# Convolution taps of four channel tiles as split float32r products, and the convolution's norm in halves

## The chip, the cores and the metric

One Trainium2 chip; the kernel runs on one core of it. The metric is the device time of one execution in microseconds (us), the median of several. Engines are named as in the profile: PE (TensorE's matmuls), PEld (its weight loads), DVE (VectorE), ACT (ScalarE), POOL (GpSimd), SP (SyncE, which issues the loads).

## The reference, cut to what matters

Four layers over 512 tokens of 1024 channels, in float32. Layers 0 and 3 have the convolution mixer:

```python
def mixer_conformer_conv(x, w_pw1, b_pw1, w_dw, b_dw, ln_g, ln_b, w_pw2):
    h = x @ w_pw1 + b_pw1
    a, g = jnp.split(h, 2, axis=-1)
    h = a * jax.nn.sigmoid(g)
    h = causal_depthwise_conv(h, w_dw) + b_dw      # 31 taps along the tokens
    h = jax.nn.silu(layer_norm(h, ln_g, ln_b))
    return h @ w_pw2
```

Layer 1 has a spatial gating unit and layer 2 a short convolution of 3 taps. In each layer, after the mixer: `x = layer_norm(ALPHA * x + h)`, then a gated feed-forward of width 2816 with a second `layer_norm(ALPHA * x + ...)`, then a gated embedding is added. That makes eight norms of the residual stream (four behind `mixer_out`, four behind `ffn_out`) and two inside the convolution mixers.

## The kernel before

Activations lie transposed: a tile is 128 channels x 512 tokens, and x is eight tiles. PE multiplies in float32r: every operand is split into a high part (rounded) and a low part (the rest), and a product is three matmuls, high weights x low data, low weights x high data, high x high. Weights come in units of 128x1024 words (two 128-row blocks of 512 columns) in a ring of six slots: SP loads a unit when PE has freed its slot, ACT casts it to the high part (`split`, L879), DVE subtracts to get the low part (`weight_lo`, L1158), PE uses it. A group is 512 output columns, a unit holds two of its rows of tiles; a stage has several groups, and PE accumulates a group in one half of the eight PSUM banks (`take_half` waits until the readers of the group two before are done).

Each engine runs one order written out by hand, with semaphore waits; nothing in it is reordered. What ACT and DVE do for coming units (`split_to`, `lo_to`) stands in that order between the work of the stages.

**The stage `conv_in`** (layers 0 and 3) has four groups of four units (units 0 to 15). A group gives two tiles of `a` and two of `g`; ACT takes the sigmoid (L1036), DVE multiplies (`gated_input`, L1469) into `conv_x`, which has 30 zero columns ahead of the tokens. Of the eight channel tiles, DVE convolves tiles 0 to 3 with all 31 taps, one multiply-add instruction a tap (`convolve`, L1461), and between them it makes the low part of one more unit every three taps. Of tiles 4 to 7 PE does 20 taps each, in float32, as products with diagonal matrices which ACT writes, 20 behind each group's sigmoids (`diag`, L1041); DVE does the other 11. Then comes the norm of all eight tiles over the channels: a mean of tiles 0 to 3 is taken off first (`centre`), PE sums over the partitions (`stats`), DVE and ACT apply the result tile by tile for all 512 tokens.

**The stage `mixer_out`** has two groups of four units in layers 0, 2 and 3. PE does the first one over all tokens and the second one in token halves (h=0, then h=1), so that the norm of half 0 runs while PE works on half 1. For each half DVE does `last_enter`/`half_centre`/`half_first_sums` for the first group's four tiles and `half_evict`/`half_sums_of` for the second group's; PE sums over partitions in `stats_half`, and ACT and DVE apply it. For h=1 `stats_half` sums the last four tiles on PE, one float32 matmul each (L682). The next stage (`ffn_in`) starts with `first_groups`: four units of its first group for h=0, two units (AHEAD) of the second for h=0, then h=1. PE does `stats_half` for h=1 within the third unit of the first of these.

`ffn_out` and `ple_gate` hand over in the same way.

Of the kernel before, what the change touches and what calls it, by code (L numbers as in the profile page):

```python
# [5 lines left out]
ALU = mybir.AluOpType  # L6
# [13 lines left out]
TAPS_PE = 20  # L20
# [43 lines left out]
class Stage:  # L64
# [4 lines left out]
    def __init__(self, kind, layer, k_tiles):  # L69
        self.kind, self.layer, self.k_tiles = kind, layer, k_tiles  # L70
        self.groups = []
        self.src0 = self.gate0 = self.prod0 = self.norm = self.out0 = self.stats_g = None


def plan():
# [3 lines left out]
    at = {"unit": 0, "g": 0, "mark": 0, "norm": 0, "x": DT, "gate": 0, "prod": 0, "halves": 0}  # L79
# [29 lines left out]
    def norm(s):  # L109

        s.norm, s.stats_g = at["norm"], at["g"]
        at["norm"] += 1
        freed[at["g"]] = ("var_ready", at["norm"])
        at["g"] += 1
        write(s)

    def norm_halves(s):

        s.norm = at["halves"]
        at["halves"] += 1  # L120

# [4 lines left out]
    for layer in range(DEPTH):  # L126
        width = DT
        if layer % 3 == 0:
            s = stage("conv_in", layer, DT, 4)
            s.taps_g = at["g"]  # L130
            freed[at["g"]] = ("z_ready", 5 * at["norm"] + 5)
            at["g"] += 1
            norm(s)
# [36 lines left out]
def trunk(nc, ins, out):  # L170
# [6 lines left out]
    with ctx:  # L177
# [73 lines left out]
        def half_bank(s, h, i):  # L251

            return bank(s.groups[-1].g + 1 - h, 2 * h + i)
# [9 lines left out]
        def norm_lo(s, m):  # L263

            return (a_lo, m) if s.kind == "mixer_out" else gate_lo(m)
# [23 lines left out]
        DIAG_A = 2 * DT * SEQ // (TILES * P)  # L289
        DIAG_H = CONV_AT // SEQ + -(-DT * CW // SEQ)  # L290
        assert TAPS_PE - DIAG_A <= SEQ // P and DIAG_H + TILES <= HL

        def diag(i, k):

            at = (i * DIAG_A + k) * P
            return a_f32[:, at:at + P] if k < DIAG_A else tiles(h_f32, DIAG_H + i)[:, (k - DIAG_A) * P:(k - DIAG_A + 1) * P]
# [21 lines left out]
        def sem(name):  # L318
# [18 lines left out]
        sums_ready = sem("sums_ready")  # L337
# [18 lines left out]
        stats_done = sem("stats_done")  # L356
        mean_saved = sem("mean_saved")
        var_ready = sem("var_ready")
        std_ready = sem("std_ready")
        norm_ready = sem("norm_ready")  # L360
        affine_ready = sem("affine_ready")
        diag_ready = sem("diag_ready")
        taps_done = sem("taps_done")
# [38 lines left out]
                   "var_ready": var_ready, "rowsum_saved": rowsum_saved, "uf_ready": uf_ready}  # L402
# [134 lines left out]
        def _(pe):  # L537
# [101 lines left out]
            def centre(s):  # L639

                pe.wait_ge(ysum_ready, s.norm + 1)
                take_half(s.stats_g)

                pe.matmul(bank(s.stats_g, 0), ones_r[:, :], ysum[:, :], start=True, stop=True).then_inc(centre_done, 1)

            def stats(s):


                n = s.norm
                sum_z, sum_sq = bank(s.stats_g, 1), bank(s.stats_g, 2)
                z7 = tiles(h_f32, CONV_Y + DT - 1)
                pe.wait_ge(sums_ready, 2 * n + 1)
                pe.matmul(sum_z, ones[:, :], tiles(tmp, 5), start=True, stop=False)
                pe.wait_ge(z_ready, 5 * n + 5)
                pe.matmul(sum_z, ones[:, :], z7, start=False, stop=True).then_inc(stats_done, 1)
                pe.wait_ge(sq_ready, 5 * n + 5)
                pe.matmul(sum_sq, ones[:, :], tiles(tmp, 3), start=True, stop=False)
                pe.wait_ge(sums_ready, 2 * n + 2)  # L660
                pe.matmul(sum_sq, ones[:, :], tiles(tmp, 4), start=False, stop=True).then_inc(stats_done, 1)
# [9 lines left out]
            def stats_half(s, h):  # L671

                sum_z, sum_sq = hcol(half_bank(s, h, 0), 0), hcol(half_bank(s, h, 1), 0)
                if h == 0:
                    pe.wait_ge(half_sums, 3 * s.norm + 1)
                else:
                    pe.wait_ge(first_summed, 2 * s.norm + 2)
                    pe.wait_ge(z_pair, 4 * s.norm + 2 * h + 1)
                last = pe.matmul(sum_z, ones[:, :], hcol(tiles(tmp, 5), h), start=True, stop=(h == 0))
# [3 lines left out]
                last.then_inc(half_stats, 1)  # L683
                pe.wait_ge(half_sums, 3 * s.norm + h + 2)
                pe.matmul(sum_sq, ones[:, :], hcol(tiles(tmp, 4), h), start=True, stop=True).then_inc(half_stats, 1)
# [12 lines left out]
            def half_by_k(s, grp, ku, h, normed=None, between=None):  # L698

                slot = (grp.unit + ku) % RING  # L700
                for a in range(UK):
                    k = ku * UK + a
                    hi, lo = source(s, k)
                    if normed is not None:
                        pe.wait_ge(half_hi, DT * (2 * normed.norm + h) + k + 1)
# [3 lines left out]
                    if normed is not None:  # L709
                        pe.wait_ge(half_lo, TILES * (2 * normed.norm + h) + k // 2 + 1)  # L710
# [6 lines left out]
            def half_by_tile(s, grp, ku, h, signal, normed=None):  # L717

                slot = (grp.unit + ku) % RING
                if normed is not None:  # L720
                    pe.wait_ge(half_hi, DT * (2 * normed.norm + h) + (ku + 1) * UK)
                    pe.wait_ge(half_lo, TILES * (2 * normed.norm + h) + ku + 1)
# [32 lines left out]

            def first_groups(s, grp, second, normed):
# [50 lines left out]
            for s in stages:  # L807
                for grp in s.groups:
                    if s.kind in ("ffn_in", "ple_gate") and grp.index < 2:
                        if grp.index == 0:  # L810
                            first_groups(s, grp, s.groups[1], stages[stages.index(s) - 1])
                        continue
                    take_half(grp.g)
# [19 lines left out]
                if s.kind == "conv_in":  # L833

                    take_half(s.taps_g)
                    for i in range(TILES):
                        pe.wait_ge(prod_ready, s.prod0 + 3 + i // 2)
                        pe.wait_ge(diag_ready, TILES * (s.layer // 3) + i + 1)
                        for k in range(TAPS_PE):
                            last = pe.matmul(bank(s.taps_g, i), diag(i, k), conv_x[:, TILES + i, k:k + SEQ],  # L840
                                             start=(k == 0), stop=(k == TAPS_PE - 1))
                        last.then_inc(taps_done, 1)
                        if i == 2:
                            centre(s)
                    stats(s)
# [26 lines left out]
        def _(act):  # L872
# [27 lines left out]

            def load_sqrt():

                own.settle()
                own.add(act.activation(small[:, 120:121], ones[:, 0:1], ACT.Sqrt))

            def norm_first(s, z):

                n = s.norm
                act.wait_ge(centre_done, n + 1)
                act.activation(mean[:, :], bank(s.stats_g, 0), ACT.Copy, scale=2.0).then_inc(centre_saved, 1)  # L910
                act.wait_ge(z_ready, 5 * n + 1)
                act.activation(tiles(tmp, 0, 4), z(0, 4), ACT.Square).then_inc(sq_ready, 1)
# [23 lines left out]
            def half_moments(s, h):  # L936

                at = hcol(half_bank(s, h, 0), 0)
                act.wait_ge(half_stats, 2 * (2 * s.norm + h) + 1)
# [3 lines left out]
            def half_root(s, h):  # L943
                act.wait_ge(half_var, 2 * s.norm + h + 1)
                act.activation(hcol(var, h), hcol(var, h), ACT.Sqrt).then_inc(half_std, 1)

            def half_affine_pair(s, h, q):

                e = 2 * s.norm + h
                name = "ln1" if s.kind == "mixer_out" else "ln2"  # L950
                act.wait_ge(half_norm, TILES * e + q + 1)
                for m in (2 * q, 2 * q + 1):
                    act.activation(hcol(tiles(a_hi, m), h), hcol(tiles(xf, m), h), ACT.Identity,
                                   bias=col(name + "_b", s.layer, m), scale=col(name + "_g", s.layer, m))\
                        .then_inc(half_hi, 1)
                for m in (2 * q, 2 * q + 1):
                    act.wait_ge(half_hi, DT * e + m + 1)
                    act.activation(hcol(tiles(xf, m), h), hcol(tiles(xf, m), h), ACT.Identity,
                                   bias=col(name + "_b", s.layer, m), scale=col(name + "_g", s.layer, m))\
# [26 lines left out]
            def norm_second(s, z):  # L986

                n = s.norm
                act.wait_ge(part_summed, n + 1)
                for j in range(TILES):  # L990
                    act.wait_ge(z_ready, 5 * n + 2 + j)
                    act.activation(tiles(tmp, j), z(TILES + j, 1), ACT.Square).then_inc(sq_ready, 1)

            def norm_root(s):

                n = s.norm
                load_sqrt()
                act.wait_ge(stats_done, 2 * n + 1)
                act.activation(var[:, :], bank(s.stats_g, 1), ACT.Square).then_inc(mean_saved, 1)
                act.copy(mean[:, :], bank(s.stats_g, 1)).then_inc(mean_saved, 1)  # L1000
# [678 lines left out]
```

## Time and profile before

| | |
|---|---|
| median of 3 runs | 2708.64 us (2707.3 to 2709.38) |
| the profiled execution | 2708.42 us, span 2706.6 us |
| granted TensorE clock, mean | 0.987 |
| PE / PEld busy | 2625.6 / 2237.0 us |
| DVE / ACT busy | 1475.0 / 945.0 us |

The span is the time from the first to the last instruction. Busy time is the union of an engine's records; PE's matmuls overlap in their records, so the time of one is read from the distance of two starts, not from its duration. A granted clock of 1.00 is 2.4 GHz, 0.50 is 1.2 GHz.

### The profile page before, as it was taken

The page shows a single profiled execution, that of the slowest core. Times are in us where ns is not written, and L with a number is a line of the kernel's source. Part 1 is how long each engine was busy: PE and PEld are TensorE (multiplying, and loading weights), DVE is VectorE, ACT ScalarE, POOL GpSimd, SP SyncE. Part 2 cuts the span into 40 slices and gives each one's busy share as a digit, 9 for nine tenths or more (in the row PEclk, how much of TensorE's full clock was granted, in tenths as well). Part 3 has the DMA queues.
Part 4 walks back from the last instruction along what each step waited for, and adds up shares of the span by engine and source line. Part 5 has one row for each costly group of instructions (what it writes and reads, how often), then busy time and mean ns, then how long its engine had stood idle before and what let it go on. Part 6 is the DMA issues. An engine that isn't in the chain of part 4 may idle for free. (4 is left out here: it accounts for less than half of the span.)

```text
span 2706.6 us, 32719 instructions
## 1 busy us (share of the span) xinstructions
PE 2625.6 (97%) x14173; PEld 2237.0 (83%) x14173; DVE 1475.0 (54%) x1723; ACT 945.0 (35%) x1274; POOL 0.8 (0%) x7
## 2 busy tenths in 40 slices
PE   8969999999999999999999999999999969999998
PEld 7638988899787898888998888888998549888898
DVE  6998333366553564332674473332678987333265
ACT  5225322235333253222252243322355135222234
POOL 0000000000000000000000000000000000000000
PEclk9989999999999999999999999999999989999999
DMA  4101333322332223333223323333222002333322
GB/s 154 55 0 63 109 100 95 102 94 86 117 101 78 70 72 108 99 96 101 86 94 98 97 64 115 95 98 105 86 92 95 32 24 78 96 99 94 108 79 70
DMA packets 189635, 237.44 MB, mean 88 GB/s; under 512 B 14332, under 2 KB 134964, under 8 KB 189364
## 3 DMA queue, kind: packets, MB, share of 16 engines
q1 hardware_dynamic: 189492, 235.36, 27.5%
q8 instruction: 111, 1.82, 0.3%
q14 instruction: 32, 0.26, 0.0%
HBM read 233.21 MB, written 2.10 MB: 87 GB/s over the span
## 5 line engine op out<-in xcount | busy, mean ns | idle before, releaser
L1158 DVE TENSOR_TENSOR w_lo<-raw,w_hi 128x1024 fp32r<-128x1024 f32 x432 | 518.9, 1222 | 633.3 <-ACT w_hi L879 632.5
L879 ACT CAST w_hi<-raw 128x1024 fp32r<-128x1024 f32 x432 | 446.4, 1050 | 744.3 <-DMA raw<-in_ffn_w_up_dram 332.1
L604 PE MATMUL psum<-a_hi,w_lo 128*128 128x512 f32 x864 | 336.1, 389 | 0.0
L605 PE MATMUL psum<-a_lo,w_hi 128*128 128x512 f32 x864 | 336.1, 389 | 0.0
L606 PE MATMUL psum<-a_hi,w_hi 128*128 128x512 f32 x864 | 336.1, 389 | 0.0
L696 PE MATMUL psum<-a_hi,w_lo 128*128 128x256 f32 x1216 | 313.3, 285 | 0.0
L696 PE MATMUL psum<-a_hi,w_hi 128*128 128x256 f32 x1216 | 310.5, 283 | 0.0
L696 PE MATMUL psum<-h_hi,w_hi 128*128 128x256 f32 x1264 | 270.9, 283 | 0.0
L604 PE MATMUL psum<-h_hi,w_lo 128*128 128x512 f32 x632 | 246.2, 390 | 0.0
L606 PE MATMUL psum<-h_hi,w_hi 128*128 128x512 f32 x632 | 245.9, 389 | 0.0
L605 PE MATMUL psum<-h_lo,w_hi 128*128 128x512 f32 x632 | 245.9, 389 | 0.0
L696 PEld LDWEIGHTS psum<-a_hi,w_hi 128*128 128x128 f32 x1216 | 233.9, 192 | 0.5
L696 PEld LDWEIGHTS psum<-a_hi,w_lo 128*128 128x128 f32 x1216 | 233.8, 192 | 0.5
L1461 DVE SCALAR_TENSOR_TENSOR h_f<-h_f,prm 128x512 f32<-128x512 f32 x336 | 226.2, 746 | 0.2
L696 PEld LDWEIGHTS psum<-h_hi,w_hi 128*128 128x128 f32 x1264 | 214.6, 192 | 1.3 <-issue 1.0
L696 PE MATMUL psum<-h_hi,w_lo 128*128 128x256 f32 x768 | 196.9, 286 | 0.0
L606 PEld LDWEIGHTS psum<-a_hi,w_hi 128*128 128x128 f32 x864 | 162.2, 188 | 33.9
L604 PEld LDWEIGHTS psum<-a_hi,w_lo 128*128 128x128 f32 x864 | 162.2, 188 | 33.6
L605 PEld LDWEIGHTS psum<-a_lo,w_hi 128*128 128x128 f32 x864 | 162.2, 188 | 33.3
L696 PE MATMUL psum<-h_lo,w_hi 128*128 128x256 f32 x912 | 166.7, 283 | 0.0
L696 PEld LDWEIGHTS psum<-h_hi,w_lo 128*128 128x128 f32 x768 | 147.3, 192 | 1.3 <-issue 1.0
L619 PE MATMUL psum<-a_hi,w_lo 128*128 128x512 f32 x376 | 146.3, 389 | 0.0
(230 smaller groups left out, 3864.9 us busy)
## 6 DMA issues: line engine op xcount, KB each, us to landing
raw<-in_ffn_w_gate_dram SPq DMA_DIRECT2D x176, 256.0 KB, 2.8
raw<-in_ffn_w_up_dram SPq DMA_DIRECT2D x176, 256.0 KB, 3.1
raw<-in_ffn_w_down_dram SPq DMA_DIRECT2D x176, 256.0 KB, 2.7
raw<-in_a_w_pw_dram SPq DMA_DIRECT2D x96, 256.0 KB, 2.9
raw<-in_ple_w_gate_dram SPq DMA_DIRECT2D x64, 256.0 KB, 2.8
raw<-in_b_w_in_dram SPq DMA_DIRECT2D x64, 256.0 KB, 2.9
raw<-in_c_w_in_dram SPq DMA_DIRECT2D x48, 256.0 KB, 2.9
raw<-in_b_w_out_dram SPq DMA_DIRECT2D x32, 256.0 KB, 2.8
```

The source lines that it names most:

```text
L604: pe.matmul(bank(grp.g, j), st_lo, mv_hi, start=(k == 0), stop=False)
L605: pe.matmul(bank(grp.g, j), st_hi, mv_lo, start=False, stop=False)
L606: done = pe.matmul(bank(grp.g, j), st_hi, mv_hi, start=False, stop=False)
L619: pe.matmul(bank(grp.g, j), st_lo, mv_hi, start=(k == 0), stop=False)
L696: return pe.matmul(hcol(bank(grp.g, 2 * h + j // 2), j % 2), w, hcol(mv, h), start=start, stop=stop, skip_group_check=True)
L879: act.copy(hi_u[u % RING], raw_u[u % RING]).then_inc(hi_ready, 1)
L1158: dve.tensor_tensor(lo_u[u % RING], raw_u[u % RING], hi_u[u % RING].bitcast(F32), ALU.subtract)\
L1461: own.add(dve.scalar_tensor_tensor(y, x, w, y, ALU.mult, ALU.add))
```

## The change

PE takes all 31 taps of tiles 4 to 7, as three float32r matmuls a tap (high and low diagonal, high and low input). ACT writes 62 diagonals a tile: those of tile 4 behind the first group's sigmoids, those of the next three behind the last group's. ACT and DVE also split the input of these tiles (`conv_hi`, `conv_lo`). The last tile's taps run in token halves; the norm is then made in halves too (`conv_norm`), half 0 of it beside the last taps of half 1. `mixer_out` of layers 0 and 3 starts with half 0 of its first group (`conv_mixer`). For all eight norms of the residual stream DVE now sums the last four tiles of h=1, and `stats_half` for h=1 stands behind the four units of h=0, with two matmuls.

```diff
-TAPS_PE = 20
+TAP_PARTS = ((0, 16), (16, TAPS_A))
+TAPS_LAST = 10
 # PE
+            def tap(s, i, k, o, x0, n):
+                x_hi, x_lo = (conv_split(i, part)[:, x0 + k:x0 + k + n] for part in range(2))
+                pe.matmul(o, diag(i, k, 0), x_lo, start=(k == 0), stop=False)
+                pe.matmul(o, diag(i, k, 1), x_hi, start=False, stop=False)
+                return pe.matmul(o, diag(i, k, 0), x_hi, start=False, stop=(k == TAPS_A - 1))
+            def conv_taps(s):
+                c = s.layer // 3
+                pe.wait_ge(pe_done, s.groups[-1].end())
+                for i in range(TILES):
+                    pe.wait_ge(conv_lo_ready, TILES * c + i + 1)
+                    for h in range(2 if i == TILES - 1 else 1):
...
+                        for part, (k0, k1) in enumerate(TAP_PARTS):
+                            if h == 0:
+                                pe.wait_ge(diag_ready, 2 * (TILES * c + i) + part + 1)
+                            for k in range(k0, k1):
+                                last = tap(s, i, k, o, h * HALF, HALF if i == TILES - 1 else SEQ)
+                                if h == 1 and k == TAPS_LAST:
+                                    conv_stats(s, 0)
...
+                            if i == TILES - 2 and part == 0:
+                                take_half(s.taps_g + 1)
+                                centre(s)
             def stats_half(s, h):
...
-                for j in range(TILES if h == 1 else 0):
-                    pe.wait_ge(z_pair, 4 * s.norm + 2 * h + j // 2 + 1)
-                    last = pe.matmul(sum_z, ones[:, :], hcol(tiles(xf, TILES + j), h), start=False, stop=(j == TILES - 1))
...
+            def conv_mixer(s, grp, second, normed):
+                take_half(grp.g)
+                for ku in range(grp.units):
+                    pe.wait_ge(*lo_of_unit(grp.unit + ku))
+                    if ku < grp.units - 1:
+                        half_by_k(s, grp, ku, 0, normed)
+                    else:
+                        half_by_tile(s, grp, ku, 0, enter_done, normed)
+                    if ku == 1:
+                        conv_stats(normed, 1)
+                take_half(second.g)
+                for ku in range(AHEAD):
+                    pe.wait_ge(*lo_of_unit(second.unit + ku))
+                    half_by_k(s, second, ku, 0)
+                for ku in range(grp.units - 1):
+                    half_by_k(s, grp, ku, 1, normed).then_inc(pe_done, 1)
+                half_by_tile(s, grp, grp.units - 1, 1, pe_done, normed)
+                centre_half(s, 0)
+                for ku in range(AHEAD, second.units):
+                    pe.wait_ge(*lo_of_unit(second.unit + ku))
+                    if ku < second.units - 1:
+                        half_by_k(s, second, ku, 0)
+                        centre_half(s, 1)
+                    else:
+                        half_by_tile(s, second, ku, 0, half_done)
+                for ku in range(second.units - 1):
+                    half_by_k(s, second, ku, 1, between=(lambda: stats_half(s, 0)) if ku == 1 else None)\
+                        .then_inc(pe_done, 1)
             def first_groups(s, grp, second, normed):
...
-                    half_by_k(s, grp, ku, 0, normed, (lambda: stats_half(normed, 1)) if ku == 2 else None)
+                    half_by_k(s, grp, ku, 0, normed)
+                stats_half(normed, 1)
 # ACT
+            def conv_diag(s, i):
+                c = s.layer // 3
+                if i == 0:
+                    act.wait_ge(taps_lo_ready, c + 1)
+                if i == 1:
+                    act.wait_ge(pe_done, s.groups[-1].end())
+                for part, (k0, k1) in enumerate(TAP_PARTS):
+                    if i >= 2:
+                        act.wait_ge(taps_done, 8 * c + 2 * (i - 2) + part + 1)
+                    for k in range(k0, k1):
+                        act.activation(diag(i, k, 0), ident[:, :], ACT.Copy,
+                                       scale=col("a_w_dw", c * TAPS_A + k, TILES + i))
+                        ins_ = act.activation(diag(i, k, 1), ident[:, :], ACT.Copy,
+                                              scale=taps_lo[:, k * DT + TILES + i:k * DT + TILES + i + 1])
+                    ins_.then_inc(diag_ready, 1)
 # ACT, epilogue of conv_in, around the sigmoids of each group
+                    if grp.index == 3:
+                        act.wait_ge(prod_ready, s.prod0 + 3)
+                        conv_hi(s, 0)
+                        conv_hi(s, 1)
...
-                    for k in range(TAPS_PE):
...
+                    if grp.index == 0:
+                        act.copy(taps_hi, prm_taps(s)).then_inc(taps_hi_ready, 1)
+                        conv_diag(s, 0)
                     if grp.index == 3:
+                        conv_diag(s, 1)
+                        split_more(AHEAD)
                         act.wait_ge(prod_ready, s.prod0 + 4)
...
+                        conv_hi(s, 2)
+                        conv_hi(s, 3)
+                        conv_diag(s, 2)
+                        conv_diag(s, 3)
+                        conv_squares(s)
+                        conv_norm(s)
 # DVE, epilogue of conv_in
                     if grp.index == 0:
+                        dve.wait_ge(taps_hi_ready, s.layer // 3 + 1)
+                        dve.tensor_tensor(taps_lo, prm_taps(s), taps_hi.bitcast(F32), ALU.subtract).then_inc(taps_lo_ready, 1)
                         gated_input(s, s.groups[0])
                         own.settle()
                         ahead = s.groups[3].unit + s.groups[3].units + LEAD
                         convolve(s, 0, *w, 0, 18, TAPS_A, "a_b_dw", lo_end_at=ahead)
                         gated_input(s, s.groups[1])
                         convolve(s, 0, *w, 18, TAPS_A, TAPS_A, "a_b_dw", fresh=False, lo_end_at=ahead)
-                        own.settle()
-                        convolve(s, 2, *w, 0, 4, TAPS_A, "a_b_dw", lo_end_at=ahead)
                     if grp.index == 2:
                         gated_input(s, s.groups[2])
+                        own.settle()
                         ahead = s.groups[3].unit + s.groups[3].units + LEAD
+                        convolve(s, 2, *w, 0, 4, TAPS_A, "a_b_dw", lo_end_at=ahead)
+                        conv_lo(s, 0)
+                        conv_lo(s, 1)
                         convolve(s, 2, *w, 4, 14, TAPS_A, "a_b_dw", fresh=False, lo_end_at=ahead)
                         gated_input(s, s.groups[3])
-                        convolve(s, 2, *w, 14, TAPS_A, TAPS_A, "a_b_dw", fresh=False)
+                        convolve(s, 2, *w, 14, 24, TAPS_A, "a_b_dw", fresh=False)
+                        conv_lo(s, 2)
+                        conv_lo(s, 3)
+                        lo_more(AHEAD)
+                        convolve(s, 2, *w, 24, TAPS_A, TAPS_A, "a_b_dw", fresh=False)
                         norm_centre_sum(y)
                     if grp.index == 3:
+                        conv_sums_of(s)
+                        conv_norm(s)
 # DVE, mixer_out
+                if s.layer % 3 == 0:
+                    enter_half(s, first, 0)
+                    lo_to(last.unit + last.units)
+                    enter_half(s, first, 1)
+                    for h in range(2):
+                        half_centre(s, h)
+                        half_first_sums(s, h)
+                    lo_to(last.unit + last.units + AHEAD)
+                    last_finish(s, last)
+                    return
```

## Rows read from the trace of the kernel before

**Rows 1.** The page's busy times: us, share of the span, instructions.

```profile
PE 2625.6 (97%) x14173; PEld 2237.0 (83%) x14173; DVE 1475.0 (54%) x1723; ACT 945.0 (35%) x1274; POOL 0.8 (0%) x7
```

**Rows 2.** Timeline of PE, from the taps to the mixer's output (layer 0), layer 3.

```profile
101.85 13.97 PE L840 MATMUL psum<-h_f,a_f 128*128 128x512 f32 x32
...
184.99 2.08 PE L655 MATMUL psum<-tmp,ones 128*128 128x512 f32 x2 [13.98 <-DVE tmp L1213]
...
197.64 0.76 PE L594 MATMUL psum<-a_hi,w_lo 128*128 128x512 f32 x1 [6.50 <-ACT a_hi L1010]
...
2114.60 3.67 PE L840 MATMUL psum<-h_f,a_f 128*128 128x512 f32 x8
...
2269.54 0.67 PE L679 MATMUL psum<-tmp,ones 128*128 128x256 f32 x2
```

**Rows 3.** Timeline of ACT behind the first group of layer 0's `conv_in`.

```profile
37.15 4.80 ACT L1041 ACTIVATE a_f<-ident,prm 128x128 f32<-128x128 f32 x16
...
43.02 1.99 ACT L879 CAST w_hi<-raw 128x1024 fp32r<-128x1024 f32 x2
```

**Rows 4.** Timeline of DVE in the same stage.

```profile
44.09 1.22 DVE L1158 TENSOR_TENSOR w_lo<-raw,w_hi 128x1024 fp32r<-128x1024 f32 x1 [1.71 <-ACT w_hi L879]
45.24 4.06 DVE L1461 SCALAR_TENSOR_TENSOR h_f<-h_f,prm 128x512 f32<-128x512 f32 x6
...
65.86 1.23 DVE L1158 TENSOR_TENSOR w_lo<-raw,w_hi 128x1024 fp32r<-128x1024 f32 x1 [1.23 <-ACT w_hi L879]
...
70.98 1.40 DVE L1469 SCALAR_TENSOR_TENSOR h_f<-psum,prm,tmp 128x512 f32<-128x512 f32 x2
...
100.35 1.41 DVE L1469 SCALAR_TENSOR_TENSOR h_f<-psum,prm,tmp 128x512 f32<-128x512 f32 x2
```

**Rows 5.** Timeline of PE: the first matmuls of units 4 and 8.

```profile
36.36 0.39 PE L604 MATMUL psum<-h_hi,w_lo 128*128 128x512 f32 x1
...
58.12 0.39 PE L604 MATMUL psum<-h_hi,w_lo 128*128 128x512 f32 x1
```

**Rows 6.** The chain that ended last (start, us, what): matmuls over half the tokens.

```profile
2603.61 33.10 PE psum L696 x276
```

**Rows 7.** Timeline of DVE in layer 0's `mixer_out`.

```profile
222.50 1.22 DVE L1259 SCALAR_TENSOR_TENSOR xf<-xf,psum 128x1024 f32<-128x1024 f32 x1 [1.50 <-PE psum L621]
...
229.30 0.68 DVE L1277 TENSOR_TENSOR tmp<-xf 128x512 f32<-128x512 f32 x1
...
231.42 1.22 DVE L1271 TENSOR_TENSOR xf<-xf,mean 128x1024 f32<-128x1024 f32 x1
...
238.18 2.00 DVE L1306 TENSOR_TENSOR tmp<-tmp,xf 128x256 f32<-128x256 f32 x4
```

**Rows 8.** Timeline of PE: the sums of h=1, layer 0's mixer and layer 3's `ffn_out`.

```profile
257.96 0.60 PE L679 MATMUL psum<-tmp,ones 128*128 128x256 f32 x2
...
2651.81 0.60 PE L679 MATMUL psum<-tmp,ones 128*128 128x256 f32 x2
2652.25 1.89 PE L682 MATMUL psum<-xf,ones 128*128 128x256 f32 x8
2654.49 0.70 PE L685 MATMUL psum<-tmp,ones 128*128 128x256 f32 x2 [0.35 <-DVE tmp L1313]
```

**Rows 9.** Timelines of DVE and ACT behind these sums in layer 3.

```profile
2655.49 0.68 DVE L1317 TENSOR_TENSOR xf<-xf,mean 128x512 f32<-128x512 f32 x1
...
2661.64 0.69 DVE L1343 TENSOR_TENSOR h_hi<-xf,a_hi 128x512 fp32r<-128x512 f32 x1 [0.41 <-ACT xf L958]
...
2659.53 1.10 ACT L953 ACTIVATE a_hi<-xf,prm 128x256 fp32r<-128x256 f32 x2 [1.63 <-DVE xf L1337]
```

**Rows 10.** An idle stretch in layer 1: timeline, then windows (engines' busy us, clock, DMA share, GB/s).

```profile
881.17 6.26 PE L855 MATMUL psum<-h_f,a_f 128*128 128x128 f32 x32 [5.39 <-DVE tmp L1634]
...
881.20:884.00 2.80, 2.80 (x13) 2.80 (x14) 2.63 (x4) 1.12 (x2) 0.00 (x0) 0.50 0.00 0
884.00:887.00 3.00, 3.00 (x19) 3.00 (x19) 2.72 (x5) 0.70 (x2) 0.00 (x0) 0.62 0.00 0
```

More of the change, by code:

```diff
@@ L107, in stage @@
         return s
[L109 to L115, printed above, removed]
     def norm_halves(s):
@@ L639, in centre @@
             def centre(s):
[L643 to L661, printed above, removed]
+                pe.wait_ge(ysum_ready, s.layer // 3 + 1)
@@ new lines, in centre, with conv_stats @@
+                pe.matmul(bank(s.taps_g + 1, 0), ones_r[:, :], ysum[:, :], start=True, stop=True).then_inc(centre_done, 1)
+            def conv_stats(s, h):
+                pe.wait_ge(conv_sums, 4 * (s.layer // 3) + 2 * h + 1)
+                pe.matmul(hcol(half_bank(s, h, 0), h), ones[:, :], hcol(tiles(tmp, 5), h), start=True, stop=True)\
+                    .then_inc(half_stats, 1)
+                pe.wait_ge(conv_sums, 4 * (s.layer // 3) + 2 * h + 2)
+                pe.matmul(hcol(half_bank(s, h, 1), h), ones[:, :], hcol(tiles(tmp, 4), h), start=True, stop=True)\
+                    .then_inc(half_stats, 1)
@@ L833, in _ @@
                 if s.kind == "conv_in":
[L835 to L838, printed above, removed]
-                        for k in range(TAPS_PE):
[L840 to L845, printed above, removed]
+                    conv_taps(s)
                 if s.kind == "sgu_u":
@@ L899, in _, with load_silu @@
             act.wait_ge(prm_ready, 2)
+            def load_silu():
+                own.settle()
+                own.add(act.activation(small[:, 121:122], ones[:, 0:1], ACT.Silu))
             def load_sqrt():
@@ L1092, in mixer_out @@
                 first, last = s.groups
+                if s.layer % 3 == 0:
+                    split_to(last.unit + last.units)
+                    for h in range(2):
+                        half_centre(s, h)
+                        half_first_squares(s, h)
+                    split_to(last.unit + last.units + AHEAD)
+                    last_group(s)
+                    return
                 split_to(first.unit + first.units + LEAD)
@@ L1189, in norm_centre_sum, with conv_sum @@
                 dve.tensor_tensor(ysum[:, :], tiles(tmp, 4), tiles(tmp, 5), ALU.add).then_inc(ysum_ready, 1)
-            def norm_sums(s, z):
-                n = s.norm
-                dve.wait_ge(z_ready, 5 * n + 1)
-                own.add(dve.tensor_tensor(tiles(tmp, 4, 2), z(0, 2), z(2, 2), ALU.add))
+            def conv_sum(total, part, *waits):
+                for ready, count in waits:
+                    dve.wait_ge(ready, count)
                 own.settle()
-                own.add(dve.tensor_tensor(tiles(tmp, 5), tiles(tmp, 4), tiles(tmp, 5), ALU.add))
-                dve.wait_ge(sq_ready, 5 * n + 1)
+                own.add(dve.tensor_tensor(total, total, part, ALU.add))
@@ new lines, in conv_evict @@
+            def conv_evict(s, i, h=None):
+                z, o = tiles(h_f32, CONV_Y + TILES + i), taps_bank(s, i, h or 0)
+                part = (lambda ap: ap) if h is None else (lambda ap: hcol(ap, h))
+                dve.wait_ge(taps_done, 8 * (s.layer // 3) + (2 * i + 2 if h is None else 7 + h))
+                dve.scalar_tensor_tensor(part(z), part(o), col("a_b_dw", s.layer // 3, TILES + i), part(mean[:, :]),
+                                         ALU.add, ALU.subtract).then_inc(z_ready, 1)
@@ new lines, in conv_sums_of @@
+            def conv_sums_of(s):
+                c = s.layer // 3
+                y = lambda m, n: tiles(h_f32, CONV_Y + m, n)
+                sum_z, sum_sq = tiles(tmp, 5), tiles(tmp, 4)
+                dve.wait_ge(centre_saved, c + 1)
+                dve.tensor_tensor(three(y(0, 4), 4), three(y(0, 4), 4), many(mean[:, :], 4), ALU.subtract).then_inc(z_ready, 1)
+                conv_evict(s, 0)
+                dve.wait_ge(z_ready, 6 * c + 1)
+                own.add(dve.tensor_tensor(tiles(tmp, 4, 2), y(0, 2), y(2, 2), ALU.add))
+                conv_evict(s, 1)
+                own.settle()
+                own.add(dve.tensor_tensor(sum_z, sum_sq, sum_z, ALU.add))
+                dve.wait_ge(sq_ready, 6 * c + 1)
@@ L1241, in norm_finish @@
[L1241 to L1251 removed]
+                dve.tensor_tensor(sum_sq, tiles(tmp, 0), tiles(tmp, 1), ALU.add).then_inc(part_summed, 1)
@@ new lines, in conv_lo, with enter_half @@
+            def conv_lo(s, i):
+                dve.wait_ge(conv_hi_ready, TILES * (s.layer // 3) + i + 1)
+                dve.tensor_tensor(conv_split(i, 1), conv_x[:, TILES + i, :], conv_split(i, 0).bitcast(F32), ALU.subtract)\
+                   .then_inc(conv_lo_ready, 1)
+            def enter_half(s, grp, h):
+                for q in range(2):
+                    if h == 0:
+                        dve.wait_ge(enter_done, TILES * (s.layer // 3) + 2 * q + 2)
+                    else:
+                        dve.wait_ge(pe_done, grp.tile(2 * q + 1))
+                    z = tile3h(xf, 2 * q, 2, h)
+                    own.add(dve.scalar_tensor_tensor(z, z, ALPHA, pair_bank(grp.g, q, h), ALU.mult, ALU.add))
+                own.settle()
+                own.add(dve.tensor_tensor(tile3h(tmp, 4, 2, h), tile3h(xf, 0, 2, h), tile3h(xf, 2, 2, h), ALU.add))
+                own.settle()
+                dve.tensor_tensor(hcol(ysum, h), hcol(tiles(tmp, 4), h), hcol(tiles(tmp, 5), h), ALU.add)\
+                   .then_inc(y_ready, 1)
@@ L1302, in half_sums_of @@
                 dve.wait_ge(first_summed, 2 * n + h + 1)
-                for j in range(TILES if h == 0 else 0):
+                for j in range(TILES):
                     dve.wait_ge(z_pair, 4 * n + 2 * h + j // 2 + 1)
@@ L1350, in last_finish @@
                 half_sums_of(s, 0)
-                if s.kind == "mixer_out" and grp.units == SKEW:
+                if s.kind == "mixer_out" and s.layer % 3 == 2:
                     half_first_sums(s, 1)
```

294 lines of the change are left out of this document (156 added, 138 removed).

## The prediction

> **What bounds the kernel now.** I read the busy times first: PE is busy for 2625.6 of 2706.6 us [rows 1], so what PE does and where it stands still decides nearly everything. Next I read PE's timeline for its gaps. Each of the two convolution layers has two large ones, 14.0 and 6.5 us in layer 0 [rows 2]: PE has finished the taps, and DVE and ACT make the norm. From the start of the taps (101.85) to the start of `ffn_in` the stretch has 148.9 us. That start isn't a row; I take it 7.2 us (60 half matmuls of 0.12) ahead of the sums of h=1, which PE does within the third unit: 257.96 - 7.2 = 250.76 [rows 8]. In layer 3 it is 2269.54 - 7.2 - 2114.60 = 147.7 us [rows 2]. Last I read DVE's and ACT's timelines in `conv_in`, for the change loads both ahead of the taps. The reader is to see that DVE is never idle there except where it waits for ACT [rows 4].
>
> **Prices.** 96 float32r matmuls of 512 columns take 21.76 us from unit 4 to unit 8 [rows 5]: 0.227 each. Half matmuls take 33.10 / 276 = 0.120 [rows 6]. A float32 matmul of 256 columns takes two records; eight records stand between 2652.25 and 2654.0, so 0.44 each [rows 8]. A diagonal costs ACT 0.294 (16 in 4.80, of which the last is not overlapped) [rows 3]. A tap on two tiles costs DVE 1.33 (4.06 for three pairs), a low part of a unit 1.15 [rows 4].
>
> **Where the taps will start.** Today ACT writes 20 diagonals behind the first sigmoids and gets to unit 8's cast at 43.02 [rows 3]; DVE waits 1.71 us for it and starts its low part at 44.09 [rows 4]. Now a copy and a handshake with DVE come first (0.9 us), then 62 diagonals, 18.2 us: 37.15 + 0.9 + 18.2 = 56.2. The cast is done at 57.25. Behind ACT's diagonals stands the cast, behind DVE's low part stand all its taps, and behind those `gated_input` of the second group. DVE's low part of unit 8 thus moves from 44.09 to 57.3. From there to the second `gated_input` DVE needs 26.9 us less the 1.2 of another wait that is over by then [rows 4], which gives 82.9 to 84.3.
> PE: unit 8 is 0.4 us late (58.1 to 58.5), units 9 to 11 just hold (DVE 5.1 us a unit, PE 5.44). The fourth group would start at 80.3 but its PSUM half is free only at 84.3: PE stands 4.0 us, and ends `conv_in` at 106.1 in place of 101.7. DVE ends tile pair 0 with 13 taps and 4 low parts, 21.9 us, at 106.1; `gated_input` of group 2 takes 1.4, then 4 taps and a low part 6.1, then `conv_lo` 0.7: 114.3. (Now it is at 100.35 because DVE does 4 taps before it [rows 4].) PE's taps wait for that `conv_lo`, so they start at 114.3, **12.4 us later** than at 101.85. ACT's pace with float32r output isn't in the rows; were it a fifth off, this moves by 3.7 us either way.
>
> **The taps.** Three tiles: 3 x 93 x 0.227 = 63.3. The last in halves: 186 x 0.120 = 22.3. `centre` 0.2, the two sums of half 0 0.9. **86.7 us**. That they read odd columns with float32r is not in the trace; bounds are 0.227 (dense) and 0.86 (the float32 tap of today, 69.1 us for 80 [rows 2]). I take 0.227, since four passes at 0.216 make that 0.86, so an odd start cost those nothing.
> The Trainium skill ("TensorE: Matmul & The Clock Gate", Back-to-back issue gap) gives N/2.4 + 2.5 ns for an isolated matmul, 216 ns at 512 columns, and lower when pipelined. Taps and halves would be some 5 us shorter a layer by it; the sum goes by the rows.
> The diagonals behind keep up: ACT has tile 5's at 128 (PE wants them at 135), tile 6's at 151 (156), tile 7's at 170 (178). The means are taken at 170, and DVE's sums of tiles 4 to 6 end near 183, before half 0 of the last tile at 189. The norm of half 0 needs about 7 us and has 12. So the gaps of 14.0 and 6.5 us and the slow restart are really gone.
>
> **The mixer.** 384 half matmuls are 46.1 us, sums and centres 2.0. Its weights wait for nothing: unit 22's slot is free at 222 and PE wants the unit at 231. But the order costs a new wait. PE does two units of the second group before half 1 of the first, so from the end of the first group to `stats_half` of h=0 only 10.3 us of work remain (0.24 + 7 x 1.44), against 16.2 today. DVE's work there: today 222.50 to the end of the adds at 240.1, 17.6 us [rows 7]. Off: 1.3 (entering by halves), 1.1 (a low part), 0.9 (a wait). On: `half_first_sums` of h=1, 231.42 - 229.30 = 2.1. It needs 16.3. **PE stands 6.0 us**, then 1.2 for the squares' sum (0.8 today). Behind that wait in PE's queue stand the rest of h=1 and then `ffn_in`; nothing else can fill it.
>
> **The clock.** After 5.4 us of idleness in layer 1 the granted clock was 0.50 and stayed down until about 886.3 (the window 884 to 887 has 0.62, so the last quarter of it ran at full rate), 5.1 us after the restart at 881.17 [rows 10]. At half rate a matmul of 512 columns takes 0.427 for 0.227, so 5.1 us lose 2.4 us. So the taps lose **2.4** behind the gap of 8.2 us (106.1 to 114.3); the mixer **1.6**, part of it hidden in the second wait. What is lost in `conv_in` hides in that gap.
>
> **Sum of a convolution layer:** 12.4 + 2.4 + 86.7 + (46.1 + 2.0 + 7.2 + 1.6) = 158.4 against 148.9 and 147.7: **+9.5 and +10.7 us**.
>
> **The eight norms.** Four float32 matmuls go from h=1, 1.77 us, and the small wait with them (0.35 in the row) [rows 8]; the DVE adds (2 us) end as PE arrives, 11.6 us into the stage. But the sums now stand 5.8 us of PE work ahead of the first use of h=1. From `half_less_mean` to the low part is 6.8 us (2655.49 to 2662.3, high part from 2659.53) [rows 9]; counted from the new sums, the low part is ready 0.45 us after PE wants it. Net 1.7 each, **-13.6 us**. Bounds: 0 and 2.5 for that wait.
>
> **Total:** +20.2 - 13.6 = +6.6 on the profiled execution's 2708.4 (span 2706.6 and 1.8 around it; the median of the runs is 2708.6, the same): **2715 us**. DMA's amount is unchanged. Silu on halves I price as the Identity halves of today, 2.0 us a pair of tiles, where PE needs 2.9 a unit.
>
> **Rivals.**
> (a) ACT's diagonals don't reach PE (they are written in the shade, DVE isn't held): the taps start at 102, minus 12.4 and 2.4 in each layer, 2715 - 30 = **2685**. For it: ACT is idle half of the time [rows 1]. Against: the 1.71 us wait of DVE behind only 20 diagonals [rows 4]. It decides for faster once the 62 diagonals cost PE under 9 us a layer. Chance 0.10.
> (b) The mixer's wait isn't there, DVE having caught up: minus 6.4 and 1.6 in each layer, **2699**. 0.10.
> (c) Waits as I say, but the clock stays up or falls for less: 2715 - 8 = **2707**. For it: after 1.7 us of idleness in layer 3 nothing fell. Against: my gaps are longer than the 5.4 of [rows 10]. 0.13.
> (d) The later sums of h=1 cost more than they save, 2.5 us of waiting a norm: **2731**. 0.10.
> (e) Taps dearer than dense matmuls, by 0.03 us each: +14 a layer, **2743**. 0.05.
> The forecast as it stands (2707 to 2723) has 0.52.
>
> **Numbers.** 0.2% is 5.4 us, about what a measurement of this kernel can tell from no change: faster is under 2703.2, slower over 2714.1. Faster: (a), (b) and a little of the forecast's low side, 0.24. Same: (c) and the lower part of the forecast, 0.28. Slower: 0.48. The range runs from (b) to (d), 2695 to 2730; (a) and (e) are left out. The forecast's own range is 2707 to 2723.
>
> **What the profile would show.** Right: `split` of unit 8 near 57; DVE idle some 14 us before `weight_lo` of unit 8; gaps of PE of 4 us in the fourth group, 8 us before the first tap and 6 us before the first `stats_half` of the mixer, each convolution layer; clock 0.50 behind the latter two; no gap from the first tap to the mixer's first sums; no wait over 1 us in h=1 of `first_groups`. Wrong: taps that start near 102, tap matmuls over 0.23 apart, half-norm chains longer than 7 us, or a mean clock near 0.99.

## The result, and the profile after

The changed kernel takes **2744.76 us** (median of 4 runs, 2744.3 to 2745.65), the one before 2709.01 on the same chip: ratio 1.0133 [1.0118, 1.0148], some 36 us slower. The forecast was 2715, its range 2695 to 2730: the sign was the likeliest one, the size was missed by 30 us. The profiled execution took 2745.65 us, span 2743.8, at a mean granted clock of 0.986 (2708.42, 2706.6 and 0.987 before), so all terms below are read against +37.2 us.

The page of the kernel after, busy times. Beside [rows 1], PE has 738 more matmuls and 31.3 us more of busy time, ACT 117 us more, DVE 37 us less:

```profile
PE 2656.9 (97%) x14911; PEld 2334.6 (85%) x14911; DVE 1437.8 (52%) x1693; ACT 1062.1 (39%) x1666; POOL 0.8 (0%) x7
```

**The convolution layer.** Timeline of PE after, in layer 0 (start, duration, what; in brackets the idle time before it and what ended it). It answers to [rows 2] and [rows 8]:

```profile
84.52 0.80 PE L636 MATMUL psum<-h_hi,w_lo 128*128 128x512 f32 x1 [3.63 <-DVE h_f L1626]
...
114.57 0.77 PE L690 MATMUL psum<-h_hi,a_hi 128*128 128x512 f32 x1 [6.62 <-DVE h_hi L1382]
...
204.56 0.28 PE L692 MATMUL psum<-h_lo 128*128 128x256 f32 x1
204.68 0.28 PE L748 MATMUL psum<-a_hi,w_lo 128*128 128x256 f32 x1
...
252.13 1.22 PE L733 MATMUL psum<-tmp,ones 128*128 128x256 f32 x2 [6.62 <-DVE tmp L1453]
253.65 1.22 PE L736 MATMUL psum<-tmp,ones 128*128 128x256 f32 x2 [0.30 <-DVE tmp L1460]
...
274.90 0.60 PE L733 MATMUL psum<-tmp,ones 128*128 128x256 f32 x2
...
2306.98 0.60 PE L733 MATMUL psum<-tmp,ones 128*128 128x256 f32 x2
```

The two gaps of [rows 2], 14.0 and 6.5 us, are gone: from the last tap to the mixer's first matmul there are 0.12 us. Three others stand in their place: 3.6 in the fourth group, 6.6 before the first tap (8.2 forecast; `conv_in` ended at 107.95 and not 106.1, the tap itself where it was forecast), 6.6 before the mixer's first sums. Behind the 3.6 us the matmuls stand 0.43 us apart until 87.2, which is half rate; that is most of why `conv_in` ended later. The timeline of DVE after shows where the first two come from, as [rows 4] did:

```profile
57.49 1.22 DVE L1274 TENSOR_TENSOR w_lo<-raw,w_hi 128x1024 fp32r<-128x1024 f32 x1 [14.37 <-ACT w_hi L957]
...
113.75 1.36 DVE L1382 TENSOR_TENSOR h_hi<-h_f,h_hi 128x542 fp32r<-128x542 f32 x2
```

DVE stands 14.4 us (before: 1.7) for unit 8's high part, which ACT casts at 56.41, behind 62 diagonals. The windows after (stretch, summed time, busy time of PE, PEld, DVE, ACT and POOL, granted clock, share and GB/s of DMA) show the clock behind the first tap and behind the mixer's wait, at or near 0.50 as in [rows 10]:

```profile
108.00:114.50 6.50, 0.00 (x0) 0.00 (x0) 6.50 (x11) 6.50 (x20) 0.00 (x0) 0.76 0.22 81
114.50:119.00 4.50, 4.43 (x12) 3.58 (x13) 4.50 (x8) 4.50 (x16) 0.00 (x0) 0.59 0.00 0
...
252.00:257.00 5.00, 4.58 (x15) 3.68 (x16) 4.31 (x8) 2.33 (x6) 0.00 (x0) 0.50 0.01 3
```

What a convolution layer costs: `ffn_in` now starts 96 half matmuls (11.52 us) ahead of the sums of h=1, at 274.90 - 11.52 = 263.38, against 250.76: **+12.6 us**. In layer 3 it is 2295.46 against 2269.54 - 7.2 = 2262.34, of which 20.57 us of lateness are carried in from the earlier layers (`conv_in` starts at 2047.89, before at 2027.33): **+12.6**. Together 25.2 of the 37.

**The eight norms.** At the last transposes PE is 36.7 us later than before (2733.43 against 2696.7). Less the 25.2, the remaining 11.5 us are put down to them: **+1.4 us each** on average, where 1.7 were to be saved. This is where the forecast broke. The table of waits after (who waits for whom: us in total, times, longest):

```profile
PE psum L748 <- DVE w_lo L1274: 19.7, 13, 2.6
PE psum L733 <- DVE tmp L1453: 14.6, 3, 6.6
PE psum L690 <- DVE h_hi L1382: 13.0, 2, 6.6
PE psum L636 <- DVE h_f L1626: 7.2, 2, 3.6
```

The first line is a wait that I didn't have; its eight long ones, one a norm, are 1.9 to 2.6 us. The other three are the waits forecast (of the 14.6 us, 1.7 in layer 2 were there before). Timelines of DVE and PE after in layer 3's `ffn_out` norm, h=1, show one case of it:

```profile
2690.73 1.22 DVE L1274 TENSOR_TENSOR w_lo<-raw,w_hi 128x1024 fp32r<-128x1024 f32 x1
2692.15 0.69 DVE L1464 TENSOR_TENSOR xf<-xf,mean 128x512 f32<-128x512 f32 x1 [0.20 <-ACT mean L1054]
...
2695.47 0.69 DVE L1484 TENSOR_TENSOR xf<-xf,rstd 128x512 f32<-128x512 f32 x1
2696.08 1.22 DVE L1274 TENSOR_TENSOR w_lo<-raw,w_hi 128x1024 fp32r<-128x1024 f32 x1
```

```profile
2691.27 0.59 PE L736 MATMUL psum<-tmp,ones 128*128 128x256 f32 x2
...
2694.55 0.64 PE L748 MATMUL psum<-h_hi,w_hi 128*128 128x256 f32 x4
2697.36 0.39 PE L748 MATMUL psum<-a_hi,w_lo 128*128 128x256 f32 x1 [2.16 <-DVE w_lo L1274]
```

PE takes two more units at h=0 behind the sums. The low part of the first is written at 2690.73; that of the second stands in DVE's order behind `half_root` and the first `half_scale` of h=1 and is written only at 2696.08 (ACT had cast its high part by 2694.6). PE wants it some 3 us after the sums and stands 2.2 us. And in six of the eight norms the clock falls behind so short a wait. Windows after, same place:

```profile
2692.00:2697.00 5.00, 3.10 (x24) 2.92 (x24) 4.82 (x6) 2.27 (x5) 0.00 (x0) 1.00 0.00 0
2697.00:2699.00 2.00, 1.65 (x12) 1.65 (x13) 1.59 (x4) 2.00 (x5) 0.00 (x0) 0.92 0.00 0
2699.00:2702.00 3.00, 3.00 (x16) 3.00 (x15) 2.93 (x6) 2.89 (x7) 0.00 (x0) 0.50 0.00 0
2702.00:2705.00 3.00, 3.00 (x27) 3.00 (x26) 1.53 (x3) 2.44 (x5) 0.00 (x0) 0.98 0.00 0
```

The granted clock is 1.00 until 2697, and 0.50 (1.2 GHz) from 2699 to 2702.

What the fall adds can be read from two norms in a row, with the same wait of 2.16 us. PE's sums of h=0 in layer 1's mixer, layer 1's `ffn_out` and layer 2's mixer, first before, then after:

```profile
976.03 0.60 PE L679 MATMUL psum<-tmp,ones 128*128 128x256 f32 x2
...
1358.08 0.60 PE L679 MATMUL psum<-tmp,ones 128*128 128x256 f32 x2
...
1585.71 0.70 PE L679 MATMUL psum<-tmp,ones 128*128 128x256 f32 x2 [1.70 <-DVE tmp L1306]
```

```profile
989.62 0.60 PE L733 MATMUL psum<-tmp,ones 128*128 128x256 f32 x2
...
1373.70 0.60 PE L733 MATMUL psum<-tmp,ones 128*128 128x256 f32 x2
...
1601.87 0.70 PE L733 MATMUL psum<-tmp,ones 128*128 128x256 f32 x2 [1.71 <-DVE tmp L1453]
```

PE is 13.6, 15.6 and 16.2 us late. Over the first norm, behind whose wait the clock is 0.50 from 1016 to 1019, it loses 2.0 us; over the second, where the clock stays at 1.00 from 1399 to 1410, it loses 0.5. So the order alone turns -1.7 into +0.5 a norm, and a fall adds 1.5 in each of six.

### The profile page after: what moved, and what is told of

It reads as the page before. It is cut to its first block and busy times, and to the rows that moved or that the text cites. A ratio compares the mean times of both kernels' runs of the same rounds, so it can differ in the third digit from the quotient of the medians.

```text
span 2743.8 us, 34573 instructions
## 1 busy us (share of the span) xinstructions
PE 2656.9 (97%) x14911; PEld 2334.6 (85%) x14911; DVE 1437.8 (52%) x1693; ACT 1062.1 (39%) x1666; POOL 0.8 (0%) x7
## 5 line engine op out<-in xcount | busy, mean ns | idle before, releaser
L748 PE MATMUL psum<-a_hi,w_lo 128*128 128x256 f32 x1344 | 354.4, 290 | 19.7 <-DVE w_lo L1274 19.7
L748 PE MATMUL psum<-a_hi,w_hi 128*128 128x256 f32 x1344 | 350.1, 287 | 0.0
L636 PE MATMUL psum<-a_hi,w_lo 128*128 128x512 f32 x864 | 336.1, 389 | 0.0
L748 PEld LDWEIGHTS psum<-a_hi,w_lo 128*128 128x128 f32 x1344 | 264.4, 197 | 23.9 <-DVE w_lo L1274 19.9
L748 PEld LDWEIGHTS psum<-a_hi,w_hi 128*128 128x128 f32 x1344 | 264.2, 197 | 0.4
L638 PEld LDWEIGHTS psum<-a_hi,w_hi 128*128 128x128 f32 x864 | 162.2, 188 | 33.8
L636 PEld LDWEIGHTS psum<-a_hi,w_lo 128*128 128x128 f32 x864 | 162.2, 188 | 33.4
L1618 DVE SCALAR_TENSOR_TENSOR h_f<-h_f,prm 128x512 f32<-128x512 f32 x256 | 173.1, 750 | 0.1
L748 PE MATMUL psum<-a_lo,w_hi 128*128 128x256 f32 x832 | 152.8, 286 | 0.0
L636 PEld LDWEIGHTS psum<-h_hi,w_lo 128*128 128x128 f32 x632 | 119.3, 189 | 34.2 <-DVE h_f L1626 8.1
```

The source lines that it names most:

```text
L636: pe.matmul(bank(grp.g, j), st_lo, mv_hi, start=(k == 0), stop=False)
L638: done = pe.matmul(bank(grp.g, j), st_hi, mv_hi, start=False, stop=False)
L748: return pe.matmul(hcol(bank(grp.g, 2 * h + j // 2), j % 2), w, hcol(mv, h), start=start, stop=stop, skip_group_check=True)
L1618: own.add(dve.scalar_tensor_tensor(y, x, w, y, ALU.mult, ALU.add))
```

## The experiments

Of these eight, seven were timed beside the kernel before, which took 2708.6 to 2709.5 us; ratios are to it. All start from the kernel after, but for two that say otherwise.

**Splitting the change: the norms alone.** The kernel before, with only the change of the eight norms of the stream:

```diff
-                for j in range(TILES if h == 1 else 0):   # PE, stats_half
-                    pe.wait_ge(z_pair, 4 * s.norm + 2 * h + j // 2 + 1)
-                    last = pe.matmul(sum_z, ...)
...
-                    half_by_k(s, grp, ku, 0, normed, (lambda: stats_half(normed, 1)) if ku == 2 else None)
+                    half_by_k(s, grp, ku, 0, normed)
+                stats_half(normed, 1)
...
-                for j in range(TILES if h == 0 else 0):   # DVE, half_sums_of
+                for j in range(TILES):
```

> The kernel before with the change to the eight residual norms alone (DVE adds the last four tiles of h=1, the two sums stand behind the four units). Theory N, read from the trace after the change: the fourth low part of last_finish stands behind half_scale of h=1, which now comes after those sums, so PE waits 2.2 to 2.6 us for its weights in each norm, with some half-rate time behind it: each norm costs 1.4 us more, about 2709 + 11 = 2720 us. The prediction's term (each norm saves 1.7 us) would give about 2695.

Measured: 2716.71 us (six runs, 2711.36 to 2722.39), ratio 1.0027 [1.0015, 1.004]. The norms alone make the kernel slower, not 14 us faster. Its table of waits has the same new line, and the convolution's old gap:

```profile
PE psum L655 <- DVE tmp L1208: 27.9, 2, 14.0
...
PE psum L690 <- DVE w_lo L1153: 19.6, 12, 2.6
```

Its runs scatter by 11 us. The profiled one is the slowest (2722.39); summed over windows from 200 to 2700 us, it spends some 68 us at half rate, the kernel before 45. Half of the difference, up to 12 us, is the clock's, of the 14.0 by which this execution is longer (span 2720.6 against 2706.6).

**Splitting the change: the convolution alone.** The reverse of that diff, in the kernel after.

> The changed kernel with the residual norms' sums of h=1 as they were before (four matmuls on PE, within the third unit). Theory N: no wait of PE for weights in first_groups, and the convolution layers alone cost 12.6 us each, about 2709 + 25 = 2734 us. If the 37 us came from the convolution alone it would stay near 2745.

Measured: 2733.47 us, ratio 1.0092 [1.0075, 1.0109]. `w_lo` holds PE nowhere in `first_groups`; the convolution's waits are all there:

```profile
PE psum L737 <- DVE tmp L1458: 14.9, 3, 6.7
...
PE psum L636 <- DVE h_f L1631: 7.2, 2, 3.6
```

So the convolution part costs 24 us by a run of its own (2733.47 - 2709.53; 25.2 by the trace after), and the norm part +7 on the old kernel (2716.71 - 2709.53), +11 on the new one (2744.76 - 2733.47). The 4 us between these are within the scatter of the norms' run.

**Curing the norms' wait.** The unit that PE lacks is cast and its low part taken ahead of the norm's work:

```diff
 # ACT
+                split_more()
                 half_moments(s, 1)
                 half_root(s, 1)
-                split_more()
 # DVE
                 half_sums_of(s, 1)
                 lo_more()
+                lo_more()
                 half_root(s, 1)
                 half_scale(s, 1, 0)
-                lo_more()
```

> The changed kernel with the fourth cast (ACT) and the fourth low part (DVE) of each norm moved ahead of the statistics of h=1, one instruction moved on each engine. Theory N: the waits of 2.2 to 2.6 us go, DVE is 0.9 us later with half_root, so PE waits about 1.3 us for the first low part of h=1 instead; a norm is some 2 to 2.5 us cheaper than in the changed kernel: about 2745 - 18 = 2727 us (2722 to 2731). Rival: if the sums' place itself (too close to the first use of h=1) costs the time, the wait only changes its name and the time stays at 2745.

Measured: 2726.51 us, ratio 1.0065 [1.005, 1.008]: 18.2 us back, 2.3 a norm. The line of 19.7 us is down to 1.9, in waits of 0.5 at most; the head of PE's waits is now:

```profile
PE psum L733 <- DVE tmp L1453: 14.6, 3, 6.6
...
PE psum L636 <- DVE h_f L1626: 7.3, 2, 3.6
```

**The same edit on the norms alone.** On the kernel before with the norm change only, it separates the norm change's own worth from the order's fault.

> The kernel before with the change to the residual norms alone, as in norms_alone, and the fourth cast and low part ahead of the statistics of h=1 as in unit_first. The prediction's term for a norm, with DVE 0.9 us later at half_root than it assumed: minus 1.77 and 0.35, plus 0.9 to 1.3 of waiting for the first low part, so minus 0.8 to 1.2 a norm: 2709 - 8 = 2701 us (2697 to 2704). Rival: the sums' later place eats the saving of four matmuls whole, and it stays at 2709.

Measured: 2702.21 us, ratio 0.9974 [0.9963, 0.9984], 14.5 under the norms alone. Now the norm change pays, but 6.4 us (0.8 a norm) and not 13.6. What it waits for instead is h=1 itself; of the table of waits:

```profile
PE psum L690 <- DVE h_hi L1338: 3.4, 4, 0.9
```

A second line like it (3.3 us, 4 times) is that of `a_lo`. These 0.9 us a norm are the wait that I had priced at 0.45: I read it as the low part that DVE now makes first pushing the chain back; that wasn't tried apart. It explains half of the 0.9 us by which a norm saves less than forecast (0.8 for 1.7). Another 0.2 us is a wait for a unit's low part right behind the sums (at 1378.35 in layer 1's `ffn_out`); the rest isn't explained.

**The diagonals ahead of unit 8.** Three casts are put between the 62 diagonals of the first tile:

```diff
                         ins_ = act.activation(diag(i, k, 1), ident[:, :], ACT.Copy, scale=...)
+                        if i == 0 and k in (7, 14, 23):
+                            split_more()
```

> The changed kernel with ACT's casts of units 8, 9 and 10 put between the first group's 62 diagonals (after 16, 30 and 48 of them). Prediction's step: DVE no longer waits 14 us for unit 8, PE no longer waits 3.6 us in the fourth group, the first tap starts near 104 instead of 114.6 and without the gap of 6.6 us, no half-rate stretch behind it: 11 to 13 us less a layer, about 2745 - 24 = 2721 us. Rival: another thing holds the first tap (ACT's hi parts behind split_to(20)), then under 5 us a layer.

Measured: 2715.44 us (eight runs, 2712.45 to 2719.36), ratio 1.0025 [1.0015, 1.0036]: 29 us back. Timelines of DVE and PE in `conv_in`:

```profile
43.94 1.23 DVE L1276 TENSOR_TENSOR w_lo<-raw,w_hi 128x1024 fp32r<-128x1024 f32 x1 [0.80 <-ACT w_hi L957]
```

```profile
101.56 0.39 PE L653 MATMUL psum<-h_hi,w_hi 128*128 128x512 f32 x1
...
102.06 0.47 PE L690 MATMUL psum<-h_hi,a_hi 128*128 128x512 f32 x1
```

Unit 8's low part stands at 43.94 and not 57.49, and the taps start at 102.06 and not 114.57, right behind `conv_in`.

**The mixer's first sums.** In the convolution layers DVE makes two tiles' worth of the norm of half 0 before it takes the low parts ahead and the first sums of h=1:

```diff
-                        half_first_sums(s, h)
-                    lo_to(last.unit + last.units + AHEAD)
+                        if h == 0:
+                            half_first_sums(s, h)
...
                 half_scale(s, 0, 1)
+                if s.kind == "mixer_out" and s.layer % 3 == 0:
+                    lo_to(grp.unit + grp.units + AHEAD)
...
                 half_scale(s, 0, 3)
+                if s.kind == "mixer_out" and s.layer % 3 == 0:
+                    half_first_sums(s, 1)
```

> The changed kernel with two pieces of DVE's work in the convolution layers' mixer_out moved behind the adds that PE's sums of h=0 wait for: the low parts of units 24 and 25 (2.3 us) go behind half_scale 1, half_first_sums of h=1 (2.1 us) behind half_scale 3. The prediction's step (PE waits for DVE's queue there): the wait of 6.6 us falls to 2.2, some 1 us of half rate goes with it, about 5 us a layer: 2745 - 10 = 2735 us. Rival: the wait is ACT's squares or the units' loads, and then it stays near 6 us and the time at 2745.

Measured: 2734.92 us, ratio 1.0101 [1.0085, 1.0116]: 9.8 us back for both layers. The three waits at L733, of which two are those of the convolution layers, go from 14.6 us to:

```profile
PE psum L733 <- DVE tmp L1453: 5.8, 3, 2.3
```

**Is the taps' odd start what makes them dearer?** Full taps stand 0.233 us apart, not 0.227. Here every tap reads from the same column, so the kernel leaves out the taps' shift:

```diff
-x_hi, x_lo = (conv_split(i, part)[:, x0 + k:x0 + k + n] for part in range(2))
+x_hi, x_lo = (conv_split(i, part)[:, x0:x0 + n] for part in range(2))
```

> The changed kernel, but every tap reads its input from the same column (the tap's shift is left out, so the convolution isn't computed). It settles why full-width tap matmuls stand 0.233 us apart and dense ones 0.227. If the shifted start is the cause, they go to 0.227 and about 3.5 us in all; if it is the other engines' traffic beside them, they stay at 0.233 and the time at 2745.

Measured in a single run: 2744.67 us. Timelines of PE, first after (six matmuls from one row to the next), then this kernel:

```profile
140.11 0.40 PE L690 MATMUL psum<-h_hi 128*128 128x512 f32 x1
...
141.51 0.39 PE L690 MATMUL psum<-h_hi 128*128 128x512 f32 x1
```

```profile
139.77 0.39 PE L692 MATMUL psum<-h_hi 128*128 128x512 f32 x1
...
141.16 0.39 PE L692 MATMUL psum<-h_hi 128*128 128x512 f32 x1
```

1.40 and 1.39 us for six. Over the whole stretch of full taps from 121 us on the mean is 0.2335 us apart after and 0.2321 here: the shift makes about a fifth of what the taps cost over 0.227, and the rest has another cause.

**The three cures together**, the mixer's, the casts' and the norms':

> casts_between, unit_first and mixer_dve together. If the three waits are separate terms, their measured gains add: 29 + 18 + 10 from 2745 gives about 2687 us (2682 to 2695), 0.8% under the kernel before. If they share their half-rate stretches or one wait takes another's place, less: 2695 to 2705.

Measured: 2691.67 us, ratio 0.9937 [0.9925, 0.995]: faster than both kernels, 53 us under the one after. The cures' own gains add up to 29.3 + 18.2 + 9.8 = 57.3, so 4 us are missing. They may be waits that were hidden before, or half-rate stretches that the cures share; no run parts the two. Mean clock 0.995. Of its page and its waits:

```profile
PE 2641.8 (98%) x14911; PEld 2322.0 (86%) x14911; DVE 1437.2 (53%) x1693; ACT 1059.0 (39%) x1666; POOL 0.8 (0%) x7
```

```profile
PE psum L733 <- DVE tmp L1455: 6.0, 3, 2.3
PE psum L748 <- DVE a_lo L1492: 3.9, 5, 0.9
PE psum L748 <- DVE h_hi L1492: 3.5, 4, 0.9
```

## Why the prediction missed

**The step that failed is the term "The eight norms", -1.7 us each.** I counted from the new place of the sums to the low part of x, because that is what PE needs first at h=1. But between the sums and h=1 PE does two units of the second group at h=0, and those need weights. The sums moved from the third unit to behind the fourth in PE's order, and with them everything that DVE and ACT do behind them came later against PE's needs. One of these things is the low part of the second of these units, behind the norm's root and first scaling. In the kernel before that was early enough. I never asked of each thing that PE wants after the new place where it stands in the other engines' orders. The term measured +1.4 each: 3.1 off, times eight is 25 of the 30 us. That this wait is the cause is shown by its line in the norms alone, by its absence in the convolution alone, and by both runs of the cure (-18.2 and -14.5 us). Of the 3.1 us, some 2.2 are the wait (a norm without a fall lost 0.5 where 1.7 were to be saved), and the rest is the clock, for which the term had nothing: 1.5 us in each of six norms. That split is read from the trace: the norms alone, too, lose 0.5 in each of layer 1's two norms, where their clock stays up. The cure takes both away together. Rival (d) had the sign and the length of the wait (2.5 us a norm), but at 2731 its total fell short too, and it put the wait on h=1. That wait exists only once the weights come first, and then it is 0.9.

**The first tap, 12.4 us later: right.** The taps start at 114.57 (114.3 forecast), DVE's low part of unit 8 at 57.49 (57.3), and PE's stand in the fourth group is 3.63 (4.0). That ACT's diagonals are the cause is shown by the casts between them: DVE's wait goes to 0.80 and the taps to 102.06. Rival (a) falls. Moving the casts gave 29 us where my terms make 2 x (12.4 + 2.4) = 29.6; before that run I expected 24.

**The taps, 86.7 us: 1.0 too few.** From 114.57 to 204.68 are 90.1 us, of which I had given 2.4 to the slow clock. Full taps stand 0.233 apart and not 0.227, which makes 1.8 us over 279 of them; 0.8 come back, most of it because the taps ran only 3.7 us at half rate (0.59 over the 4.5 us of the second window above) and not 5.1. Rival (e) had the direction at a fifth of its price. The Trainium skill ("TensorE: Matmul & The Clock Gate", Back-to-back issue gap) would have had 0.216 or less for such a matmul; the trace shows 0.233, so it erred to the same side, and further.

**Gaps of 14.0 and 6.5 gone: right**, and hidden with room to spare.

**The mixer's wait of 6.0 us: right** (6.62, then 0.30 where I had 1.2), and the clock was 0.50 behind it. Rivals (b) and (c) fall. The cure gave 4.9 us a layer for 4.3 us less of waiting, so less than 1 us a layer came back from the clock.

**The convolution layer's sum** was +9.5 and +10.7, measured +12.6 in both. The 3.1 us of layer 0 are 0.3 in the first tap, 1.0 in the taps and 1.8 in the mixer (263.38 - 204.68 = 58.7 for 56.9); there the waits are 0.3 shorter (6.62 + 0.30 for 6.0 + 1.2), the slow clock is 1.3 dearer (from 252.1 to 258.2 PE ran at half rate, which loses some 2.9, an estimate, for 1.6), and 0.8 I didn't pin.

**Open.** Why full-width taps stand 0.233 us apart. The start column makes about a fifth of it. It isn't the work of DVE or ACT beside them either: they stand so at 161 to 169 us, where DVE is idle and ACT writes diagonals, at 176.3 to 179.1, where ACT is idle and DVE works, and at 169.8 to 171.3, where both are idle. And why the clock falls behind waits of 1.9 to 2.6 us in six norms and not behind 2.2 us in the two others.

## What to carry to other kernels

When a step moves in one engine's hand-written order, list everything that this engine takes behind the new place, weights included, and look up where each is made in the orders of the others; here eight waits of 2 us for one unit of weights, with the clock's falls behind them, cost more than the step saved. A long run of small instructions in a queue (62 diagonals of 0.29 us) is priced by what stands behind it: three casts put into it were worth 29 us. Test the parts of a change apart before it is kept or dropped: as it stood it was 1.3% slower, with three changes of order 0.6% faster.

## What the runs showed of the hardware that I had not expected

- A PE wait of 1.9 to 2.6 us, in a stream that was dense otherwise, was followed by some 3 us at a granted clock of 0.50 in six of eight norms. The same wait can go either way: before the change one of 1.7 us (and 0.8 behind it) in the mixer's norm was followed by 0.50 in layer 0 (241.5 to 244.5) and by nothing in layers 2 and 3. Rival (c) named only layer 3.
- The loss by the clock differs from run to run. The norms alone took 2711 to 2722 us, at mean clocks of 0.988 down to 0.983. The casts between scatter too (2712 to 2719 us, 0.989 to 0.992), where the four runs of the kernel after stay within 1.4 us.
- Float32r taps of 512 columns stand 0.233 us apart where the projections have 0.227 [rows 5]; taps of 256 columns have the 0.12 of the projections.
